# Carried columns of the convolutions copied by GpSimd out of SBUF, instead of by ScalarE out of PSUM

## The chip, the cores and the metric

The kernel runs on the 8 cores of one Trainium2 chip. Each core takes one prompt sequence of 2048 positions and 16 sample sequences of 4 positions, with all weights. The metric is the device time in microseconds of the slowest core.

## What is computed

The reference is one layer of a hybrid decoder: a SwiGLU block, a mixer, a second SwiGLU block. Only the mixer matters here. Its input projection feeds two branches, and both begin with a causal depthwise convolution over four positions, whose last three inputs are carried to the next stretch of the sequence and are returned as outputs.

```python
def causal_conv(x, buf, w, b):
    L = x.shape[1]
    xc = jnp.concatenate([buf.astype(x.dtype), x], axis=1)
    y = xc[:, 0:L] * w[0]
    for k in range(1, CONV_W):
        y = y + xc[:, k:k + L] * w[k]
    return y + b, xc[:, -(CONV_W - 1):]

def mixer(u, pos, rg_h0, rg_buf, ssd_h0, ssd_buf, p):
    proj = u @ p['w_in']
    rg_x, rg_g, z, xbc, dt_raw, g_rg, g_ssd = jnp.split(proj, cuts, axis=-1)
    rg_xc, rg_buf_new = causal_conv(rg_x, rg_buf, p['rg_conv_w'], p['rg_conv_b'])
    h, rg_h_new = rg_lru(rg_xc, ...)
    xbc_c, ssd_buf_new = causal_conv(xbc, ssd_buf, p['ssd_conv_w'], p['ssd_conv_b'])
    xbc_c = jax.nn.silu(xbc_c.astype(f32))
    ...
```

## The kernel before

The program of each engine is written out by hand, and every dependency is a wait on a counter of the engine that does the work (`PEd`, `ACTd`, `DVEd`, `PLd`, for TensorE, ScalarE, VectorE and GpSimd). Each engine works strictly in the order of its own program. The layer runs as three phases: the first SwiGLU block until about 677 us, the mixer until about 2110 us, then the ends of the sample states, and the second SwiGLU block.

The mixer is a loop over 40 units. A prompt unit is 512 positions (a tile) of one of 8 channel groups: four tiles make 32 units. The last 8 units hold the 64 sample positions (16 sequences of 4). The loop is pipelined over stages: in stage `i` the four engines work on unit `u = i` (projections and convolutions), on unit `v = i - 1` (gates, decay, and the chunks of the SSD scan) and on unit `w = i - 2` (the end of the recurrence and the normalised output). In some stages the merge of the finished tile (`MP`) and its output rows (`OE`, `OL`, `OM`) are worked in.

Each unit has five projections with a convolution: `rgx`, `x0`, `x1`, `B` and `C`, for k = 0 to 4, counted through as j = 5u + k. TensorE writes each into one of four PSUM banks in rotation (`pbank`); a bank may be written again once its last reader has set the key `("took", name, u)`. For each projection this follows:

- ScalarE's `evict(u, k, "wk")` (line 973) copies the bank into one of two SBUF buffers, `WK[j % 2]`, behind room for a prefix of 3 columns (48 in a sample unit, 3 for each of 16 sequences). It waits for the taps of projection j - 2, which read the same buffer.
- ScalarE's `evict(u, k, "tap")` (line 980) writes the bank, scaled by the fourth weight and with the bias added, into `xc`. This is the biased eviction.
- GpSimd's `cin(u, k)` (line 1844) copies the carried columns of the tile before (`CARR`, `CARX`; `RGCs`, `XBCs` for samples) into the prefix of `WK`. This is the prefix copy. It too waits for the taps of j - 2.
- ScalarE (line 982) then copies the last columns of the bank into the same carried columns, for the next tile. This is the carried copy. It must wait for the prefix copy, which still reads the old ones, and it is the last reader of the bank.
- VectorE's `taps(u, k)` (line 1392) adds the other three weights' products, three operations that read `WK` and `xc`.

GpSimd's other work in a stage is, in its order: `xdd` and `scd` of the scan, `yrg` (lines 1936, 1937), `xdt` (line 1888), `rsy` (lines 1704, 1706), then a prefix copy, `scd` and `stb` (lines 1883, 1873), `xcb`, which casts the RG input for TensorE's gates (line 1851), further prefix copies with `stb` and `scd` between them, and after the last prefix copy `mu1` (the square of the decay, line 1910), the merge sum `mt` (line 1954), `clamp` (line 1915) and `umu` (line 1926). At the end of a stage it issues DMAs that cast the weights of later phases.

## Time and profile before

| | us |
|---|---|
| median of 3 runs | 2962.08 (2959.61 to 2966.97) |
| the profiled execution | 2966.2 |
| its span, slowest core (core 1) | 2965.2 |
| spans of the other cores | 2933.1 to 2961.2 |
| the mixer in that span | about 677 to 2110 |

The span runs from the first to the last instruction of the slowest core. The chain of work that ended last is followed back from the last instruction, at each step to what released it. A wait in a row is the idle time of an engine just before an instruction, with the instruction that ended it; the releaser is inferred, so where two instructions end close together the later one is named even if the earlier one was the cause. ScalarE's instructions overlap: the next one starts a little before the one ahead has ended.

### The profile page before, as it was taken

To read this page: it belongs to the slowest core of one execution; us is meant where nothing else is said; L and a number is where in the kernel's file an instruction comes from. 1 tells how busy PE (TensorE), PEld (TensorE's weight loads), DVE (VectorE), ACT (ScalarE), POOL (GpSimd) and SP (SyncE) were. 2 spreads that over 40 slices of the span, in tenths; PEclk is the share of its full clock that TensorE was granted. 3 is DMA by queue.
4 is the path that set the end of the run, shared out by engine and by line. 5 is a ranking of instruction groups with operands and counts; after the bars stand their busy time and mean duration, and the time that the engine had idled before them with its cause. 6 is when DMAs were issued, how large, how long until landed. Compare 5 with 4: busy or idle time off the path is not lost.

```text
span 2965.2 us, 48807 instructions; the slowest of 8 cores (2933.1 to 2965.2 us)
## 1 busy us (share of the span) xinstructions
PE 2321.5 (78%) x14378; PEld 1231.1 (42%) x14378; DVE 1440.6 (49%) x2334; ACT 1327.1 (45%) x2625; POOL 907.5 (31%) x1333
## 2 busy tenths in 40 slices
PE   6689796956777888788887898677356348999998
PEld 3234343423444444444444444433244223444444
DVE  1132322125998867876786777734344402322222
ACT  2132222125787866766776767655322122222211
POOL 4221111024765655544554554512000000000100
PEclk9889998978998999989998999889776568999999
DMA  9966635387974555542453422445487235201201
GB/s 176 173 96 83 104 61 106 40 146 116 147 171 97 115 135 139 139 136 86 126 148 102 157 98 87 141 167 196 145 240 222 94 121 185 72 29 58 75 22 50
DMA packets 287373, 356.18 MB, mean 120 GB/s; under 512 B 125686, under 2 KB 221950, under 8 KB 280540
## 3 DMA queue, kind: packets, MB, share of 16 engines
q1 hardware_dynamic: 130460, 288.49, 29.3%
q0 software_dynamic: 156656, 64.56, 20.5%
q8 instruction: 124, 2.03, 0.3%
q14 instruction: 133, 1.09, 0.1%
HBM read 366.25 MB, written 98.04 MB: 157 GB/s over the span
## 4 chain that ended last, share of the span: by engine, by line
PE 49%; DMA 14%; DVE 14%; issue 10%; ACT 6%; POOL 4%; SPq 1%; DVEq 1%; another core or an unknown queue 0%; ACTq 0%; POOLq 0%
PE bank L424 9%; PE bank L427 8%; PE bank L472 7%; PE bank L452 6%; PE bank L630 4%; DVE arena L1392 4%; DMA arena<-sss 2%; DMA arena<-mscr 2%; DMA arena<-xp 2%; PE bank L602 2%; DMA arena<-wd 2%; DMA xms<-arena 1%; PE bank L612 1%; PE bank L488 1%; PE bank L620 1%
## 5 line engine op out<-in xcount | busy, mean ns | idle before, releaser
L1392 DVE SCALAR_TENSOR_TENSOR arena<-arena 128x512 f32<-128x512 f32 (+1 forms) x600 | 501.3, 835 | 123.4 <-ACT arena L982 59.2
L472 PE MATMUL bank<-arena 128*128 128x512 bf16 (+1 forms) x1920 | 417.1, 366 | 132.2 <-DVE arena L1498 43.5
L1363 DVE TENSOR_TENSOR arena<-arena,bank 128x512 bf16<-128x512 f32 x176 | 120.7, 687 | 533.1 <-PE bank L427 503.2
L424 PE MATMUL bank<-arena 128*128 128x512 bf16 x1408 | 341.1, 386 | 30.8 <-DVE arena L1334 7.4
L452 PE MATMUL bank<-arena 128*128 128x512 bf16 (+1 forms) x1496 | 341.6, 388 | 20.4 <-DMA arena<-wd 20.4
L427 PE MATMUL bank<-arena 128*128 128x512 bf16 x1408 | 333.7, 380 | 0.0
L918 ACT ACTIVATE arena<-bank 128x512 f32<-128x512 f32 x176 | 104.7, 597 | 488.4 <-PE bank L424 488.3
L472 PEld LDWEIGHTS bank<-arena 128*128 128x128 bf16 x1920 | 165.7, 103 | 322.7 <-issue 191.5
L452 PEld LDWEIGHTS bank<-arena 128*128 128x128 bf16 (+1 forms) x1496 | 147.7, 100 | 199.5 <-issue 37.8
L1704 POOL TENSOR_SCALAR rs<-ss 128x1 f32<-128x1 f32 (+2 forms) x134 | 33.9, 253 | 614.6 <-ACT arena L860 481.3
L424 PEld LDWEIGHTS bank<-arena 128*128 128x128 bf16 x1408 | 135.7, 99 | 192.5 <-issue 43.8
L427 PEld LDWEIGHTS bank<-arena 128*128 128x128 bf16 x1408 | 138.3, 98 | 168.2 <-issue 3.8
L1888 POOL TENSOR_TENSOR arena<-arena 128x1024 bf16<-128x1024 bf16 x64 | 135.6, 2119 | 117.5 <-ACT arena L1030 95.1
L630 PE MATMUL bank<-arena 128*128 128x512 bf16 (+1 forms) x640 | 137.6, 376 | 21.1 <-ACT arena L1012 18.5
L1321 DVE SCALAR_TENSOR_TENSOR arena<-arena,rs 128x1024 bf16<-128x1024 f32 (+1 forms) x34 | 43.4, 1283 | 219.0 <-POOL rs L1706 159.1
L980 ACT ACTIVATE arena<-bank,arena 128x512 f32<-128x512 f32 (+1 forms) x200 | 142.1, 710 | 4.7 <-DVE arena L1434 4.0
L488 PE MATMUL bank<-arena 128*128 128x256 bf16 (+1 forms) x1088 | 133.7, 276 | 0.6 <-ACT arena L982 0.6
L1498 DVE SCALAR_TENSOR_TENSOR arena<-arena,bank 128x512 f32<-128x512 f32 (+1 forms) x80 | 47.2, 589 | 163.3 <-PE bank L630 76.2
L973 ACT ACTIVATE arena<-bank 128x512 f32<-128x512 f32 (+1 forms) x200 | 105.4, 527 | 42.6 <-PE bank L472 40.2
L1407 DVE TENSOR_TENSOR arena<-arena 128x512 bf16<-128x512 f32 x128 | 101.4, 801 | 31.2 <-ACT arena L1043 23.3
L1043 ACT ACTIVATE arena<-bank 128x512 f32<-128x512 f32 x128 | 77.7, 607 | 85.0 <-PE bank L524 80.0
L488 PEld LDWEIGHTS bank<-arena 128*128 128x128 bf16 (+1 forms) x1088 | 106.0, 100 | 19.6 <-issue 3.6
(246 smaller groups left out, 4029.1 us busy)
## 6 DMA issues: line engine op xcount, KB each, us to landing
arena<-uscr SPq DMA_DIRECT2D x160, 512.0 KB, 6.3
arena<-mscr SPq DMA_DIRECT2D x40, 1280.0 KB, 8.0
arena<-x SPq DMA_DIRECT2D x46, 512.0 KB, 4.2
x<-arena SPq DMA_DIRECT2D x32, 512.0 KB, 6.4
o_sss<-arena SPq DMA_DIRECT2D x16, 1024.0 KB, 6.2
arena<-xp SPq DMA_DIRECT2D x30, 512.0 KB, 5.2
uscr<-win POOLq DMA_DIRECT2D x48, 256.0 KB, 7.4
arena<-w2s SPq DMA_DIRECT2D x22, 512.0 KB, 12.8
```

The lines of the kernel that those rows point to most:

```text
L424: ins = pe.matmul(pg[:, :], F["WG"][j][:, k, o:o + 128], F["XNT"][:, k, :], start=k == 0, stop=k == 7)
L427: ins = pe.matmul(pu[:, :], F["WU"][j][:, k, o:o + 128], F["XNT"][:, k, :], start=k == 0, stop=k == 7)
L452: ins = pe.matmul(ps[0:P, :], H[:, fc, c0:c0 + P], F["WD"][fc // 2][:, fc % 2, half * 512:(half + 1) * 512], start=fc == 0, stop=fc == 21)
L472: ins = pe.matmul(p[:, 0:t.T], slot[:, k * 256 + off:k * 256 + off + 128], X[:, k, 0:t.T], start=k == 0, stop=k == 7)
L488: ins = pe.matmul(p[0:P, s * 256:(s + 1) * 256], X[:, k, c0:c0 + P], slot[:, k * 256:(k + 1) * 256], start=k == 0, stop=k == 7)
L630: ins = pe.matmul(p[:, 0:T_], w[:, 2048 + k * 128:2176 + k * 128], YS[:, k, 0:T_], start=k == 0, stop=k == 15)
L918: a.activation(out=F["SG"][fc % 2], in_=BANK[2 * (fc % 2)][:, :], func=AF.Silu).then_inc(*ACTd.up(("sg", ph, t, fc)))
L973: a.activation(out=wk[:, 3 * sh:3 * sh + T_], in_=ps[:, 0:T_], func=AF.Copy).then_inc(*ACTd.up(("wk", j)))
L980: a.activation(out=xc[:, 0:T_], in_=ps[:, 0:T_], func=AF.Identity, scale=w3, bias=b).then_inc(*ACTd.up(("tap3", j)))
L1363: v.tensor_tensor(out=F["HT"][:, fc, :], in0=F["SG"][fc % 2], in1=BANK[2 * (fc % 2) + 1][:, :], op=ALU.mult).then_inc(*DVEd.up(("ht", ph, ...
L1392: v.scalar_tensor_tensor(out=xc[:, 0:T_], in0=wk[:, kk * sh:kk * sh + T_], scalar=PF[:, base + kk:base + kk + 1], in1=xc[:, 0:T_], op0=ALU ...
L1888: return g.tensor_tensor(out=X.rearrange("p s (h d) -> p s h d", h=4), in0=XSR.rearrange("p s (h d) -> p s h d", h=4), in1=bc(W[t.i % 2][: ...
```

## The change

ScalarE's carried copy goes. GpSimd gets a new step, `cout(u, k)`, which copies the same values from the last columns of `WK[j % 2]`, where line 973 has put the projection, into the carried columns. It waits for its own engine's prefix copy and for ScalarE's eviction into `WK`. ScalarE's next eviction into the same buffer, that of projection j + 2, now waits for this copy as well as for the taps. The key `("took", name, u)`, which frees the bank, moves to the biased eviction. The wait of ScalarE for the prefix copy goes. The five new copies stand in GpSimd's program just ahead of the prefix copies of k = 1 to 4, and, for k = 4, at the end of the stage ahead of the DMA issues.

```diff
@@ evict(u, k, part)
             if part == "wk":
                 a.wait_ge(*PEd.at(name, u))
                 if j >= 2:
                     a.wait_ge(*DVEd.at("taps", j - 2))
+                    a.wait_ge(*PLd.at("car", j - 2))
...
-            a.activation(out=xc[:, 0:T_], in_=ps[:, 0:T_], func=AF.Identity, scale=w3, bias=b).then_inc(*ACTd.up(("tap3", j)))
-            a.wait_ge(*PLd.at("cin", j))
-            a.activation(out=car[:, 0:3 * sh], in_=ps[:, T_ - 3 * sh:T_], func=AF.Copy).then_inc(*ACTd.up(("car", j), ("took", name, u)))
+            a.activation(out=xc[:, 0:T_], in_=ps[:, 0:T_], func=AF.Identity, scale=w3, bias=b).then_inc(*ACTd.up(("tap3", j), ("took", name, u)))
@@ cin(u, k)
                 if t.i:
-                    g.wait_ge(*ACTd.at("car", j - 40))
+                    g.wait_ge(*PLd.at("car", j - 40))
...
+        def cout(u, k):
+            t, gg = UNITS[u]
+            T_, sh = t.T, t.nseq
+            j = 5 * u + k
...
+            g.wait_ge(*PLd.at("cin", j))
+            g.wait_ge(*ACTd.at("wk", j))
+            g.tensor_copy(car[:, 0:3 * sh], WK[j % 2][:, T_:T_ + 3 * sh]).then_inc(*PLd.up(("car", j)))
@@ mixer(), the order of GpSimd's work in a stage
                 if u is not None:
+                    cout(u, 0)
                     cin(u, 1)
...
                     xcb(u)
+                    cout(u, 1)
                     cin(u, 2)
...
                 if u is not None:
+                    cout(u, 2)
                     cin(u, 3)
...
                 if u is not None:
+                    cout(u, 3)
                     cin(u, 4)
...
                     mt(tm, dc)
                 if u is not None:
+                    cout(u, 4)
                     if i < 5:
                         cast_mixer(ci)
```

On GpSimd, in the middle of a prompt stage, this stands in a row before. L1844 is the prefix copy, L1883 and L1873 are `scd` and `stb`, L1851 is `xcb`, L1704 and L1706 are `rsy`:

```order
L1704 TENSOR_SCALAR rs<-ss 128x4 [waits act_done,pool_done]
L1706 TENSOR_TENSOR rs<-rs,nhalf 128x4 [waits pool_done]
L1844 COPY arena<-arena 128x3 [waits dve_done]
L1883 TENSOR_TENSOR arena<-arena 128x256 [waits dve_done]
L1873 CAST arena<-arena 128x256 [waits dve_done,pe_done]
L1851 CAST arena<-arena 128x512 [waits dve_done,pe_done]
L1844 COPY arena<-arena 128x3 [waits dve_done]
L1873 CAST arena<-arena 128x256 [waits dve_done,pe_done]
L1844 COPY arena<-arena 128x3 [waits dve_done]
L1883 TENSOR_TENSOR arena<-arena 128x256 [waits dve_done]
```

At the same place of the changed kernel, L1854 is the new copy, L1841 the prefix copy, L1893 and L1883 are `scd` and `stb`, L1861 is `xcb`:

```order
L1701 TENSOR_SCALAR rs<-ss 128x4 [waits act_done,pool_done]
L1703 TENSOR_TENSOR rs<-rs,nhalf 128x4 [waits pool_done]
L1854 COPY arena<-arena 128x3 [waits pool_done,act_done]
L1841 COPY arena<-arena 128x3 [waits dve_done]
L1893 TENSOR_TENSOR arena<-arena 128x256 [waits dve_done]
L1883 CAST arena<-arena 128x256 [waits dve_done,pe_done]
L1861 CAST arena<-arena 128x512 [waits dve_done,pe_done]
L1854 COPY arena<-arena 128x3 [waits pool_done,act_done]
L1841 COPY arena<-arena 128x3 [waits dve_done]
L1883 CAST arena<-arena 128x256 [waits dve_done,pe_done]
L1854 COPY arena<-arena 128x3 [waits pool_done,act_done]
L1841 COPY arena<-arena 128x3 [waits dve_done]
```

A new copy, with a wait for ScalarE, now stands ahead of each prefix copy, and so ahead of the `scd` and `stb` behind it.

On ScalarE, this is the middle of a prompt stage before, from the exponential of a chunk (L1043) through the evictions of `x0` (L973, L980, L982) and the gate (L1051) to the next eviction and the row scaling (L1085):

```order
L1043 ACTIVATE arena<-bank4 128x512 [waits pe_done,dve_done]
L973 ACTIVATE arena<-bank0 128x512 [waits pe_done,dve_done]
L980 ACTIVATE arena<-bank0,arena 128x512 [waits act_done]
L982 ACTIVATE arena<-bank0 128x3 [waits pool_done]
L1051 ACTIVATE arena<-bank3,arena 128x512 [waits dve_done,pe_done]
L973 ACTIVATE arena<-bank1 128x512 [waits pe_done,dve_done]
L1085 ACTIVATE arena<-arena,rs 128x256 [waits pool_done,pe_done]
```

In the changed kernel (L1040, L972, L979, L1048 and L1082 are the same operations):

```order
L1040 ACTIVATE arena<-bank4 128x512 [waits pe_done,dve_done]
L972 ACTIVATE arena<-bank0 128x512 [waits pe_done,dve_done,pool_done]
L979 ACTIVATE arena<-bank0,arena 128x512 [waits act_done]
L1048 ACTIVATE arena<-bank3,arena 128x512 [waits dve_done,pe_done]
L972 ACTIVATE arena<-bank1 128x512 [waits pe_done,dve_done,pool_done]
L1082 ACTIVATE arena<-arena,rs 128x256 [waits pool_done,pe_done]
```

The 128x3 copy with its wait for GpSimd is gone, and both evictions into `WK` have a wait for GpSimd added.

## Rows read from the trace of the kernel before

**Rows 1.** the page: busy time by engine, and the engines' shares of the chain
```profile
PE 2321.5 (78%) x14378; PEld 1231.1 (42%) x14378; DVE 1440.6 (49%) x2334; ACT 1327.1 (45%) x2625; POOL 907.5 (31%) x1333
PE 49%; DMA 14%; DVE 14%; issue 10%; ACT 6%; POOL 4%; SPq 1%; DVEq 1%; another core or an unknown queue 0%; ACTq 0%; POOLq 0%
```

**Rows 2.** busy us by engine in three stretches (start:end, length, then each engine)
```profile
677.00:940.00 263.00, 200.94 (x1421) 113.76 (x1421) 224.88 (x310) 202.15 (x386) 179.25 (x221) 0.92 0.83 141
940.00:1840.00 900.00, 761.54 (x5021) 420.42 (x5022) 669.40 (x956) 627.35 (x1212) 471.73 (x596) 0.94 0.43 122
1840.00:2110.00 270.00, 189.90 (x1272) 99.02 (x1269) 134.74 (x318) 159.04 (x392) 77.30 (x165) 0.86 0.41 146
```

**Rows 3.** ScalarE's groups: line, shapes, count, busy us, mean ns, idle before
```profile
L982 ACT ACTIVATE arena<-bank 128x3 f32<-128x3 f32 x160 | 29.9, 187 | 2.5 <-POOL arena L1844 2.5
L982 ACT ACTIVATE arena<-bank 128x48 f32<-128x48 f32 x40 | 8.4, 211 | 4.7 <-POOL arena L1844 4.7
```

**Rows 4.** ScalarE in order of time: start us, us, line, operation, [idle before]
```profile
1129.31 0.78 ACT L980 ACTIVATE arena<-bank,arena 128x512 f32<-128x512 f32 x1
1129.97 0.18 ACT L982 ACTIVATE arena<-bank 128x3 f32<-128x3 f32 x1
1130.03 0.71 ACT L1051 ACTIVATE arena<-bank,arena 128x512 f32<-128x512 f32 x1
1130.59 0.63 ACT L973 ACTIVATE arena<-bank 128x512 f32<-128x512 f32 x1
1136.18 0.62 ACT L973 ACTIVATE arena<-bank 128x512 f32<-128x512 f32 x1
```

**Rows 5.** line 982 (carried copy): what it waited for, who waited for it
```profile
  POOL arena L1844: 7.2, 10
  PE bank L472: 18.6, 8
  PE bank L602: 1.7, 3
```

**Rows 6.** a sample unit in order of time, ScalarE and TensorE
```profile
1963.47 0.43 ACT L980 ACTIVATE arena<-bank,arena 128x64 f32<-128x64 f32 x1
1964.46 0.21 ACT L982 ACTIVATE arena<-bank 128x48 f32<-128x48 f32 x1 [0.56 <-POOL arena L1844]
1964.81 1.46 PE L602 MATMUL bank<-arena 128*128 128x512 bf16 x6 [0.55 <-ACT arena L982]
```

**Rows 7.** GpSimd's groups: the prefix copies of line 1844, by shape
```profile
L1844 POOL COPY arena<-arena 128x3 f32<-128x3 f32 x160 | 48.9, 306 | 84.5 <-DVE arena L1392 84.4
L1844 POOL COPY arena<-arena 128x48 f32<-128x48 f32 x40 | 9.9, 248 | 11.0 <-DVE arena L1392 11.0
```

**Rows 8.** GpSimd's waits: engine line, waited for, us in total, times, longest
```profile
POOL arena L1888 <- ACT arena L1030: 95.1, 24, 6.4
```

**Rows 9.** GpSimd in order of time in the same unit as rows 4
```profile
1128.99 0.18 POOL L1844 COPY arena<-arena 128x3 f32<-128x3 f32 x1
1133.28 0.66 POOL L1851 CAST arena<-arena 128x512 bf16<-128x512 f32 x1 [2.73 <-PE bank L537]
1138.51 0.51 POOL L1844 COPY arena<-arena 128x3 f32<-128x3 f32 x1 [3.06 <-DVE arena L1392]
```

**Rows 10.** VectorE's taps in order of time, one with a GpSimd copy beside it
```profile
1115.21 2.47 DVE L1392 SCALAR_TENSOR_TENSOR arena<-arena 128x512 f32<-128x512 f32 x3
1116.04 0.20 POOL L1844 COPY arena<-arena 128x3 f32<-128x3 f32 x1
1131.00 2.46 DVE L1392 SCALAR_TENSOR_TENSOR arena<-arena 128x512 f32<-128x512 f32 x3
```

**Rows 11.** the third unit in order of time: prefix copy, then the first tap
```profile
741.14 0.20 POOL L1844 COPY arena<-arena 128x3 f32<-128x3 f32 x1
741.51 6.00 DVE L1392 SCALAR_TENSOR_TENSOR arena<-arena 128x512 f32<-128x512 f32 x1 [1.93 <-POOL arena L1844]
```

**Rows 12.** VectorE's groups: the 512-column taps of line 1392
```profile
L1392 DVE SCALAR_TENSOR_TENSOR arena<-arena 128x512 f32<-128x512 f32 x480 | 460.8, 960 | 98.6 <-ACT arena L982 47.4 <-POOL arena L1844 2.4 <-DVE arena L1392 0.9
```

More of the change, by code:

```diff
@@ L963, in evict @@
                 w3, b = PF[:, PF_RGCW + cidx * 4 + 3:PF_RGCW + cidx * 4 + 4], PF[:, PF_RGCB + cidx:PF_RGCB + cidx + 1]
-                car = RGCs[:, g, :] if t.sample else CARR[:, g, :]
             else:
@@ L967, in evict @@
                 w3, b = PF[:, PF_SCW + cidx * 4 + 3:PF_SCW + cidx * 4 + 4], PF[:, PF_SCB + cidx:PF_SCB + cidx + 1]
-                car = XBCs[:, cidx, :] if t.sample else CARX[:, cidx, :]
             if part == "wk":
@@ L1844, in cin @@
             g.tensor_copy(WK[j % 2][:, 0:3 * sh], car[:, 0:3 * sh]).then_inc(*PLd.up(("cin", j)))
+        def cout(u, k):
+            t, gg = UNITS[u]
+            T_, sh = t.T, t.nseq
+            j = 5 * u + k
+            cidx = (gg, 2 * gg, 2 * gg + 1, 16 + gg, 24 + gg)[k]
+            if t.sample:
+                car = RGCs[:, gg, :] if k == 0 else XBCs[:, cidx, :]
+            else:
+                car = CARR[:, gg, :] if k == 0 else CARX[:, cidx, :]
+            g.wait_ge(*PLd.at("cin", j))
+            g.wait_ge(*ACTd.at("wk", j))
+            g.tensor_copy(car[:, 0:3 * sh], WK[j % 2][:, T_:T_ + 3 * sh]).then_inc(*PLd.up(("car", j)))
         def xcb(u):
```

## The prediction

> **What bounds the kernel now.** I read the page first, then a table by stretches, then the instruction groups of ScalarE and GpSimd, and last single stretches in order of time. Of the chain that ended last, 49% is TensorE, 14% VectorE, 14% DMA, 10% issue, 6% ScalarE and 4% GpSimd [rows 1]. The edit touches the mixer only, 677 to 2110 us. By stretches no engine is full there: in the first prompt tile (677 to 940) VectorE is busy 224.88 of 263 us and bounds the loop; in the other three tiles TensorE has 761.54 of 900 us, VectorE 669.40 and ScalarE 627.35; in the sample units nobody is above 189.90 of 270 us [rows 2]. So the loop of units hands the lead back and forth, and ScalarE's part in the chain is small for its load: 6% of 2965 us is 178 us, out of 1327.1 us busy, or 13%. That ratio is what I price ScalarE's savings by.
>
> **What goes from ScalarE.** 200 copies go: 160 of 128x3 (29.9 us busy) and 40 of 128x48 (8.4 us busy) [rows 3]. Busy time overstates them, since ScalarE overlaps one instruction with the next: the copy at 1129.97 lets the next instruction start at 1130.03, and it ends 0.06 us after the biased eviction ahead of it (1129.31 + 0.78 = 1130.09, against 1130.15) [rows 4]. So a prompt copy holds ScalarE for 0.06 us, together 160 x 0.06 = 9.6 us; a sample copy lies between 0.06 and its 0.211 us, 2.4 to 8.4 us together, of which I take 4. Its wait for the prefix copy goes too: 7.2 us in 10 cases [rows 5]. That is 21 us of ScalarE time, the ceiling if ScalarE led everywhere. At 13% it is 2.8 us.
>
> **What TensorE gets.** The projection's PSUM bank is now free when the biased eviction ends. TensorE waited for the carried copy 18.6 us in 8 cases at a projection and 1.7 us in 3 at a merge [rows 5]. In the prompt tiles only the 0.06 us per case goes, since the bank still waits for the eviction ahead: 8 x 0.06 = 0.5 us. In the sample units the case is another: there the copy sat 0.56 us waiting for GpSimd and TensorE stood 0.55 us behind it [rows 6]. The eviction ahead ended at 1963.47 + 0.43 = 1963.90, the copy at 1964.67; 0.77 us earlier covers the whole wait, three times: 1.7 us. Part of it is the same time as ScalarE's wait above, so I count 2.8 + 0.5 + 1.7, less about 1 for that: 4 us gained. Bounds of this side: 0 (all of it falls into another wait) and 21 us.
>
> **What GpSimd gets.** The nearest rows are its own prefix copies, same shapes, SBUF to SBUF: 0.306 us mean for 128x3 and 0.248 us for 128x48 [rows 7]. So 160 x 0.306 + 40 x 0.248 = 58.8 us more, on an engine busy 907.5 us of the span [rows 1]. It is in order, so each copy delays all behind it until GpSimd next waits anyway. It does so three times in a stage: for the x rows that ScalarE brings out of PSUM (95.1 us in all, 24 times) [rows 8], for TensorE's gate ahead of the cast of the RG input (2.73 us in the unit at 1128 us), and for the taps ahead of the last prefix copy (3.06 us there) [rows 9]. The copy of projection C falls before the first of these waits, that of rgx before the second, those of x0, x1 and B before the third. Copies of 0.31 to 0.93 us vanish in each. Behind the copy of rgx stand the prefix copy of x0 and SCD and STB of the next chunk. x0's taps start at 1131.00 [rows 10] on a prefix that was there at 1129.17 [rows 9], so even 0.64 us more leaves 1.2 us. The copy of B also waits for B's eviction: at 1136.18 + 0.62 = 1136.80 [rows 4] it is there 1.7 us before the last prefix copy at 1138.51 [rows 9]. So it costs nothing there. Where a tile begins or TensorE holds B back, this wait is longer, but next in the queue behind that prefix copy is the square of the decay, which needs ScalarE's decay, and that comes after B's eviction on ScalarE in any case.
>
> Where it isn't covered: the copy of C, at the end of a stage, stands ahead of the weight casts and the next unit's first prefix copy. In the third and fourth unit VectorE waited for that prefix copy, the first time 1.93 us, at 741.51 after the copy at 741.14 [rows 11]; 2.4 us in all [rows 12]. These two get 0.2 to 0.51 us later each: 0.4 to 1.0, I take 0.7 us lost. In the sample units the copy of x0 pushes the prefix copy of x1 by about a mean copy, 0.25 us [rows 7]; ScalarE no longer waits for that one, only VectorE's taps do.
>
> **The added wait.** ScalarE's first eviction of a projection now waits for GpSimd's copy of the projection two before. Tightest is x1, which needs the copy of rgx: GpSimd could start it at 1128.99 [rows 9], it ends 0.18 to 0.51 us later, GpSimd's signal takes 0.17 us (741.14 + 0.20 to 741.51) [rows 11], so 1129.34 to 1129.67, and the eviction of x1 began at 1130.59 [rows 4]. That leaves 0.9 to 1.2 us. Queued behind it on ScalarE would be the row scaling of the last unit and the exponentials that TensorE needs. Cost taken: 0; if the cover is gone, see the rival.
>
> **VectorE's side.** Three taps take 2.46 us with GpSimd idle at 1131.00 and 2.47 us at 1115.21 with a 128x3 prefix copy at 1116.04 in their midst [rows 10]. So a small copy costs VectorE nothing, and it is GpSimd that waits when it comes second (0.51 us at 1138.51 instead of 0.18) [rows 9]. The Trainium skill, SBUF — State Buffer, section "Who interferes with whom", states that a VectorE instruction with two SBUF inputs and a GpSimd instruction that reads SBUF exclude each other, and the second to issue blocks until the first is through. By that rule every copy that comes first takes its time from VectorE, the third rival below. The trace agrees on GpSimd's side (the 0.51 us), and not on VectorE's (2.47 against 2.46 us).
>
> What does cost VectorE is a run of GpSimd's long operations: one tap took 6.00 us behind them [rows 11]. Over all, 480 taps at 0.960 us [rows 12] against a third of 2.46, 0.82 [rows 10], make 480 x 0.14 = 67 us or more lost to such overlap. The copies shift GpSimd's long operations by some tenths, so a few per cent of this can go either way: 5 us each way in the range, 0 in the sum.
>
> **The sum.** -4 + 0.7 = -3.3 us, so 2962 us of span and 2963 for the profiled run, whose own time of 2966.2 us lies 4.1 us above the median of the runs, 2962.08. Against the median that is 2959 us, a change of 0.1%. A measurement of this kernel can tell about 0.3%, 9 us, from no change, so I forecast no difference.
>
> **Rivals.**
> Slower, GpSimd's queue becomes the bound: if GpSimd reaches the copy of rgx later than at 1128.99, or its copy and the one behind it each sit behind a VectorE instruction, the 0.9 us of cover at x1's eviction can be used up, and from there each tenth is paid in every unit. With one mean copy a unit it is 32 x 0.31 = 10 us, and the gain of 3 us is gone as well, so 2959 + 3 + 10 = 2972 us. All five copies uncovered would be 49 us. For it: GpSimd is in order and has a 0.51 us copy in the rows already. Against it: 0.9 us is what remains after one such copy. Chance 0.11.
> Faster, ScalarE leads more than the chain says: at 900 us x 70% load it is close to the others [rows 2], and the chain names one engine at a time. With 60% of the 21 us on the path, 12 us go: 2950 us. For it: the sample units, where bank, copy and prefix were one chain. Against: in the first tile VectorE is busy 224.88 of 263 us and leads. Chance 0.12.
> The port costs VectorE the copy: 160 x 0.18 = 29 us of VectorE time; VectorE's 14% of the chain is 415 us of its 1440.6 us busy, 29%, so +8 us, or 2967 us, and up to 29 us more if it leads everywhere. The pair 2.46 and 2.47 us speaks against it. Chance 0.04, half of it above 0.3%.
> The change does what it says but nothing follows is my forecast itself, 0.73.
>
> **The numbers.** Likeliest 2959 us. Its own range is 2953 to 2966 (5 us of shifted overlap and the spread of the terms). The 8-in-10 range takes in the faster case at 2950 and the slower one at 2972: 2949 to 2972, with the worst of both left out. Faster by over 0.3%: 0.12. Slower: 0.11 + 0.02 = 0.13. Within: 0.75.
>
> **What would show it.** Right: ScalarE's groups lack the two copies and its busy time falls by some 38 us, GpSimd's rises by some 59 us; no idle time of ScalarE's first eviction is put down to a GpSimd copy; the merge matmuls in the sample units lose their 0.55 us; the prefix copies still wait for the taps, but less. Wrong: ScalarE waits at the first eviction for GpSimd, VectorE's taps wait for a prefix copy in most units, or the mean of 0.960 us of a tap moves by more than 0.02 us.

## The result, and the profile after

| | before | after |
|---|---|---|
| median, us | 2963.16 (11 runs) | 2953.12 (11 runs) |
| ratio of the times, with its 95% interval | | 0.9967 (0.9954 to 0.9980) |
| the profiled execution, us | 2966.2 | 2952.4 |
| its span, slowest core, us | 2965.2 (core 1) | 2951.3 (core 4) |

The changed kernel is 0.33% faster, 9.8 us of the 2962.08 us. That lies inside the predicted range, and on the line that the prediction drew between "no difference" and "faster" (0.3%). A second measurement of the same two kernels (below) gave 0.9955 (0.9934 to 0.9977). So there is a gain of some 10 to 13 us where 3 were forecast. The chip is in some executions in a slower state, in which one or both halves of its cores are granted a lower clock; the ratios here and below leave these out, and where the profile was of one (the kernel with the copy of `rgx` behind `stb`, with 0.88 on cores 0 to 3), rows and counts are from cores 4 to 7.

The page of the changed kernel, busy time by engine and shares of the chain, against [rows 1]:

```profile
PE 2297.7 (78%) x14146; PEld 1236.9 (42%) x14378; DVE 1430.1 (48%) x2334; ACT 1314.0 (45%) x2425; POOL 958.7 (32%) x1533
PE 49%; DMA 13%; DVE 12%; issue 11%; ACT 8%; POOL 5%; SPq 2%; DVEq 1%; ACTq 0%; another core or an unknown queue 0%; POOLq 0%
```

ScalarE lost 200 instructions but only 13.1 us of busy time, since most of each copy lay under its neighbours: 0.066 us a copy. GpSimd gained 51.2 us. VectorE, whose program is unchanged, lost 10.5 us. That is the row to follow.

The groups of instructions of the changed kernel, columns as in [rows 3]: the new copy (L1854), the prefix copy (L1841, [rows 7]), the taps (L1389, [rows 12]), and one that the prediction didn't name, VectorE's product of the decay with the C·B block for a chunk, `w(v, s)` (L1404 after, L1407 before); its row of before stands in the second fence:

```profile
L1854 POOL COPY arena<-arena 128x3 f32<-128x3 f32 x160 | 51.7, 323 | 47.8 <-ACT arena L972 47.3 <-POOL arena L1955 0.3 <-POOL arena L1841 0.2
L1841 POOL COPY arena<-arena 128x3 f32<-128x3 f32 x160 | 49.2, 308 | 29.4 <-DVE arena L1389 29.0 <-DVE arena L1449 0.2 <-issue 0.2
L1389 DVE SCALAR_TENSOR_TENSOR arena<-arena 128x512 f32<-128x512 f32 x480 | 461.2, 961 | 100.0 <-ACT arena L979 33.0 <-POOL arena L1883 14.4 <-POOL arena L1841 2.3
L1404 DVE TENSOR_TENSOR arena<-arena 128x512 bf16<-128x512 f32 x128 | 93.8, 741 | 33.2 <-ACT arena L1040 20.0 <-PE bank L472 6.6 <-ACT arena L972 3.0
```

```profile
L1407 DVE TENSOR_TENSOR arena<-arena 128x512 bf16<-128x512 f32 x128 | 101.4, 801 | 31.2 <-ACT arena L1043 23.3 <-ACT arena L973 3.1 <-PE bank L472 1.3
```

The taps are as long as before (0.961 us), and so are the prefix copies. The 128 products are 7.6 us shorter. To find which, I took the time of each unit, from ScalarE's first eviction of one `rgx` to that of the next, as the median of the eight cores. In tiles 1 to 3, units 10, 14, 22 and 28 (plain units below) are shorter by the same 0.41 or 0.42 us (unit 10: 33.84 to 33.42; unit 14: 34.26 to 33.84), and units 12, 20 and 30 by 2.3, 2.1 and 1.8. Inside unit 10 the two kernels run alike to 0.02 us until one instruction. GpSimd, then VectorE, in order of time, before:

```profile
1013.13 0.18 POOL L1844 COPY arena<-arena 128x3 f32<-128x3 f32 x1
1013.27 1.05 POOL L1883 TENSOR_TENSOR arena<-arena 128x256 f32<-128x256 f32 x1
1013.15 1.72 DVE L1407 TENSOR_TENSOR arena<-arena 128x512 bf16<-128x512 f32 x2
1014.79 0.68 DVE L1498 SCALAR_TENSOR_TENSOR arena<-arena,bank 128x512 f32<-128x512 f32 x1
```

and after:

```profile
1009.92 0.18 POOL L1854 COPY arena<-arena 128x3 f32<-128x3 f32 x1
1010.05 0.64 POOL L1841 COPY arena<-arena 128x3 f32<-128x3 f32 x1
1010.65 1.07 POOL L1893 TENSOR_TENSOR arena<-arena 128x256 f32<-128x256 f32 x1
1009.95 1.30 DVE L1404 TENSOR_TENSOR arena<-arena 128x512 bf16<-128x512 f32 x2
1011.17 0.68 DVE L1495 SCALAR_TENSOR_TENSOR arena<-arena,bank 128x512 f32<-128x512 f32 x1
```

The pair of products takes 1.30 us instead of 1.72. Before, `scd(v, 1)` (L1883) was issued 0.12 us behind VectorE's first product and so stood ahead of the second, which took 1.09 us. After, the new copy goes first, the prefix copy behind it sits 0.64 us behind the first product, `scd(v, 1)` starts at 1010.65 instead of (aligned) 1010.07, and the second product, issued before it, takes 0.68. The 0.42 us passes to the merge operation (L1498, L1495), whose PSUM bank TensorE waits for, and to the whole unit.

The waits of the new copy in the changed kernel (who waited for it; us, times) show the added wait of ScalarE, once:

```profile
  DVE arena L1508: 4.4, 1
  PE bank L554: 3.4, 7
  DVE arena L1429: 2.1, 3
  ACT arena L972: 0.2, 1
```

So two theories. **P**, order on the port that VectorE and GpSimd share: the small copy moves `scd(v, 1)` behind VectorE's second product, and that is the gain of the prompt tiles. **A**, the edit's face value: ScalarE's time and the earlier release of the banks.

### The profile page after: what moved, and what is told of

Same layout as the page of the kernel before. It is cut to its first block, busy times and chain, and to the rows that moved or that the text cites. A ratio compares the mean times of both kernels' runs of the same rounds, so it can differ in the third digit from the quotient of the medians.

```text
span 2951.3 us, 48973 instructions; the slowest of 8 cores (2924.9 to 2951.3 us)
## 1 busy us (share of the span) xinstructions
PE 2297.7 (78%) x14146; PEld 1236.9 (42%) x14378; DVE 1430.1 (48%) x2334; ACT 1314.0 (45%) x2425; POOL 958.7 (32%) x1533
## 3 DMA queue, kind: packets, MB, share of 16 engines
q14 instruction: 137, 1.12, 0.1%
## 4 chain that ended last, share of the span: by engine, by line
PE 49%; DMA 13%; DVE 12%; issue 11%; ACT 8%; POOL 5%; SPq 2%; DVEq 1%; ACTq 0%; another core or an unknown queue 0%; POOLq 0%
PE bank L424 9%; PE bank L427 8%; PE bank L452 6%; PE bank L472 6%; PE bank L630 4%; DVE arena L1389 3%; DMA arena<-mscr 2%; DMA arena<-xp 2%; PE bank L602 2%; PE bank L488 2%; DMA arena<-wd 2%; PE bank L612 1%; DVE arena L1614 1%; DMA arena<-sss 1%; PE bank L620 1%
## 5 line engine op out<-in xcount | busy, mean ns | idle before, releaser
L1389 DVE SCALAR_TENSOR_TENSOR arena<-arena 128x512 f32<-128x512 f32 (+1 forms) x600 | 501.7, 836 | 125.2 <-ACT arena L979 38.7
L472 PE MATMUL bank<-arena 128*128 128x512 bf16 (+1 forms) x1831 | 396.5, 360 | 132.6 <-DVE arena L1495 36.4
L424 PE MATMUL bank<-arena 128*128 128x512 bf16 x1362 | 332.2, 385 | 33.5 <-DVE arena L1331 8.2
L452 PE MATMUL bank<-arena 128*128 128x512 bf16 (+1 forms) x1463 | 337.7, 387 | 22.3 <-DMA arena<-wd 20.4
L427 PE MATMUL bank<-arena 128*128 128x512 bf16 x1388 | 334.2, 382 | 1.2 <-issue 0.2
L918 ACT ACTIVATE arena<-bank 128x512 f32<-128x512 f32 x176 | 104.5, 596 | 489.9 <-PE bank L424 489.9
L630 PE MATMUL bank<-arena 128*128 128x512 bf16 (+1 forms) x632 | 134.6, 374 | 21.5 <-ACT arena L1009 18.5
L979 ACT ACTIVATE arena<-bank,arena 128x512 f32<-128x512 f32 (+1 forms) x200 | 141.6, 708 | 4.7 <-DVE arena L1431 4.0
L972 ACT ACTIVATE arena<-bank 128x512 f32<-128x512 f32 (+1 forms) x200 | 104.7, 524 | 46.1 <-PE bank L472 33.9
L1495 DVE SCALAR_TENSOR_TENSOR arena<-arena,bank 128x512 f32<-128x512 f32 (+1 forms) x80 | 47.3, 591 | 154.8 <-PE bank L630 76.0
L998 ACT ACTIVATE arena<-arena 128x512 bf16<-128x512 f32 (+1 forms) x160 | 85.3, 548 | 59.6 <-PE bank L561 54.8
L1893 POOL TENSOR_TENSOR arena<-arena 128x256 f32<-128x256 f32 x128 | 111.5, 871 | 0.5 <-DVE arena L1438 0.3
```

What stands on the lines that cost most here:

```text
L424: ins = pe.matmul(pg[:, :], F["WG"][j][:, k, o:o + 128], F["XNT"][:, k, :], start=k == 0, stop=k == 7)
L427: ins = pe.matmul(pu[:, :], F["WU"][j][:, k, o:o + 128], F["XNT"][:, k, :], start=k == 0, stop=k == 7)
L452: ins = pe.matmul(ps[0:P, :], H[:, fc, c0:c0 + P], F["WD"][fc // 2][:, fc % 2, half * 512:(half + 1) * 512], start=fc == 0, stop=fc == 21)
L472: ins = pe.matmul(p[:, 0:t.T], slot[:, k * 256 + off:k * 256 + off + 128], X[:, k, 0:t.T], start=k == 0, stop=k == 7)
L630: ins = pe.matmul(p[:, 0:T_], w[:, 2048 + k * 128:2176 + k * 128], YS[:, k, 0:T_], start=k == 0, stop=k == 15)
L972: a.activation(out=wk[:, 3 * sh:3 * sh + T_], in_=ps[:, 0:T_], func=AF.Copy).then_inc(*ACTd.up(("wk", j)))
```

## The experiments

All ratios are against the kernel before on the same chip. The diffs are shortened. Those of the useless copy and of the added waits are against the kernel before, the others against the changed kernel.

**Twice one side alone.** First a useless GpSimd copy added to the kernel before:

```diff
+    DUM = a.get([128, 8])
...
 evict(u, k, "wk"):
+                if j >= 2 and (j - 2) % 5 == 0 and not UNITS[(j - 2) // 5][0].sample:
+                    a.wait_ge(*PLd.at("dum", j - 2))
+        def dout(u, k):
...
+            g.wait_ge(*PLd.at("cin", j))
+            g.wait_ge(*ACTd.at("wk", j))
+            g.tensor_copy(DUM[:, 0:3 * sh], WK[j % 2][:, T_:T_ + 3 * sh]).then_inc(*PLd.up(("dum", j)))
 mixer():
+                    if not t.sample:
+                        dout(u, 0)
                     cin(u, 1)
```

> The kernel before, with all five carried copies still on ScalarE; GpSimd gets one extra copy of 128x3 numbers per prompt unit (32 in all), which reads the SBUF copy of the rgx projection and writes to a scratch tile that nobody reads, at the place where the changed kernel copies the columns of rgx: ahead of the copy-in of x0. It does no useful work. Theory P (order on the port shared by VectorE and GpSimd): the extra copy pushes GpSimd's scaling of the state, scd(v,1), behind VectorE's second product w*p (1.09 us before, 0.68 us after), and this alone is the gain of the prompt tiles. It expects -0.3 to -0.4 us per unit in tiles 1 to 3, none of the three units that are 2 us longer, so 2954 to 2957 us (ratio 0.997 to 0.998). Theory A (the gain is ScalarE's 21 us of copies and the earlier release of the PSUM banks): nothing of that is in this kernel, so 2963 us or more (ratio 1.000 to 1.001).

Measured: 0.9984 (0.9966 to 1.0002). Plain units are at 33.42 (unit 10) and 33.84 (unit 28), units 13 and 27 at -0.49 and -0.32, as in the changed kernel, with all of ScalarE's copies in place. Unit 12 was 36.1 us on all eight cores here, as on six of them before, and so tile 1 kept its time (304.3 us against 304.6). The profile answers for P; the ratio alone would not.

Second, the changed kernel with one of five copies given back to ScalarE:

```diff
 mixer():
                 if u is not None:
-                    cout(u, 0)
                     cin(u, 1)
...
 evict(u, k, "tap"), k == 0 alone:
+                a.wait_ge(*PLd.at("cin", j))
+                a.activation(out=car[:, 0:3 * sh], in_=ps[:, T_ - 3 * sh:T_], func=AF.Copy).then_inc(*ACTd.up(("car", j), ("took", name, u)))
```

> The changed kernel, with the columns of rgx alone copied by ScalarE out of the PSUM bank as before (40 of the 200 copies); the other four stay on GpSimd. Theory P: without the copy of rgx on GpSimd the product w*p of VectorE is again 1.09 us, and the prompt tiles lose their gain; what is left is that of the sample units (about 2 us) with the loss in tile 0: 2960 to 2963 us, ratio 0.999 to 1.000. Theory A: four fifths of ScalarE's relief are still there, so about -8 us: 2955 us, ratio 0.997.

Measured: 0.9999 (0.9979 to 1.0018). Four fifths of ScalarE's relief bring nothing that shows in the prompt tiles.

Third, no copy at all, so that the carried columns stay as they were loaded and the results are not the reference's:

```diff
-                    a.wait_ge(*PLd.at("car", j - 2))
...
-                    cout(u, 0)
...
-                    cout(u, 4)
```

> The kernel before without any copy of the carried columns: ScalarE's 200 copies are gone, GpSimd has none in their place, and the bank is free after the biased eviction. The carried columns are thus not updated, and the convolutions start each tile with the columns that were loaded. It is ScalarE's side of the change and the PSUM side, without GpSimd's. Theory P: nearly nothing in the prompt tiles (within 0.1 us per unit), the sample units gain 2 to 3 us, in all 2959 to 2962 us, ratio 0.999 to 0.9995. Theory A: the full -10 us and a little more, since GpSimd's cost is gone: 2950 to 2953 us, ratio 0.9955 to 0.9967.

Measured: 1.0000 (0.9985 to 1.0016). Units 14, 21, 22 are within 0.01 us of before. So A is worth nothing there. In the sample units 35 to 37 it seems to pay: 67.21 us together against 69.26. One plain unit did gain, unit 10 (-0.42), and shows the mechanism without any copy. GpSimd's `rsy` (L1702) happened to wait 0.44 us for VectorE, everything behind it came late, and VectorE's pair of products (L1403) took 1.29 us:

```profile
1008.45 1.03 POOL L1702 TENSOR_TENSOR rs<-rs,nhalf 128x4 f32<-128x4 f32 x1 [0.44 <-DVE arena L1437]
1009.45 0.47 POOL L1838 COPY arena<-arena 128x3 f32<-128x3 f32 x1
1009.89 1.06 POOL L1890 TENSOR_TENSOR arena<-arena 128x256 f32<-128x256 f32 x1
1009.19 1.29 DVE L1403 TENSOR_TENSOR arena<-arena 128x512 bf16<-128x512 f32 x2
```

Fourth, GpSimd's side alone, ScalarE's copies put back beside GpSimd's:

```diff
-            a.activation(out=xc[:, 0:T_], ...).then_inc(*ACTd.up(("tap3", j), ("took", name, u)))
+            a.activation(out=xc[:, 0:T_], ...).then_inc(*ACTd.up(("tap3", j)))
+            a.wait_ge(*PLd.at("cin", j))
+            if j:
+                a.wait_ge(*ACTd.at("took", NAMES[(k - 1) % 5], u if k else u - 1))
+            a.activation(out=DUM[:, 0:3 * sh], in_=ps[:, T_ - 3 * sh:T_], func=AF.Copy).then_inc(*ACTd.up(("took", name, u)))
```

> The changed kernel, with ScalarE's 200 copies out of the PSUM banks put back beside GpSimd's: they write to a scratch tile, wait for the copy-in as before, and the bank is free only after them. It is GpSimd's side of the change alone. Theory P: the prompt tiles keep their -0.3 to -0.4 us per unit, only the gain of the sample units is lost: 2954 to 2957 us, ratio 0.997 to 0.998. Theory A: no gain is left, and GpSimd's 200 copies cost something: 2963 to 2966 us, ratio 1.000 to 1.001.

Measured: 0.9972 (0.9951 to 0.9992). The gain of the prompt tiles stands with none of ScalarE's work removed; sample units 35 to 37 have none (70.13 us).

**Order without a copy.** A wait moves `scd(v, 1)` in the kernel before:

```diff
                 if vp:
+                    g.wait_ge(*DVEd.at("w", v, 0))
                     scd(v, 1)
                     stb(v, 1)
```

> The kernel before with one wait more and no operation more or less: GpSimd's scaling scd(v,1) waits until VectorE's first product w(v,0) has ended, so that it starts at about 11.6 us of a plain unit, where the changed kernel has it, and not at 11.0. Theory P (order on the shared port is the whole gain of the prompt tiles): VectorE's second product falls from 1.09 to 0.68 us, the plain units of tiles 1 to 3 (10, 14, 22, 28) go from 33.84 (34.26) to 33.42 (33.84) us, and the longer units 12, 20, 30 are gone: 2954 to 2957 us, ratio 0.997 to 0.998. A rival P2 (the gain needs the small copy itself, as something that VectorE passes, and not a later scd): no gain, ratio 1.000. Theory A (ScalarE and banks): ratio 1.000.

Measured: 0.9996 (0.9979 to 1.0014), a miss: the ratio shows no gain. `scd(v, 1)` moved from 10.99 to 11.77 us of unit 10 and the product fell from 1.09 to 0.68, as expected, but only in half of the units: in every second one the first product ends long before and the wait is empty. The profile also caught 22 of 48 units in the long form that goes with TensorE's lower clock (last section), so its tiles 1 to 3 are as long as before.

**Same copies, another place.** The changed kernel, one line moved:

```diff
-                    cout(u, 0)
                     cin(u, 1)
                 if vp:
                     scd(v, 1)
                     stb(v, 1)
                 if u is not None:
+                    cout(u, 0)
                     xcb(u)
```

> The changed kernel with GpSimd's copy of the rgx columns moved from ahead of the copy-in of x0 to behind stb(v,1), ahead of xcb(u): the same 200 copies on GpSimd, ScalarE relieved as in the changed kernel, but scd(v,1) is no longer pushed. Theory P: scd(v,1) starts at 11.0 us of a plain unit again, the second product is 1.09 us, and the gain of the prompt tiles is lost; ratio 0.999 to 1.001, plain units 33.84 us. Theory A: the place does not matter, ratio 0.9967, plain units 33.42 us.

Measured: 1.0014 (0.9997 to 1.0031): the whole gain is gone, with the same instructions on the same engines. GpSimd and VectorE in unit 10, core 6:

```profile
999.11 0.18 POOL L1841 COPY arena<-arena 128x3 f32<-128x3 f32 x1
999.25 1.05 POOL L1893 TENSOR_TENSOR arena<-arena 128x256 f32<-128x256 f32 x1
1001.05 0.18 POOL L1854 COPY arena<-arena 128x3 f32<-128x3 f32 x1
999.13 1.72 DVE L1404 TENSOR_TENSOR arena<-arena 128x512 bf16<-128x512 f32 x2
```

The two pairs take 1.05 and 1.72 us, as before. It is the sharpest answer to A: all of ScalarE's relief is in this kernel.

**The copy of C.** Where tile 0's time goes:

```diff
                 if u is not None:
                     cin(u, 0)
+                if 0 < i <= NU:
+                    cout(i - 1, 4)
...
                 if u is not None:
-                    cout(u, 4)
                     if i < 5:
                         cast_mixer(ci)
```

> The changed kernel with GpSimd's copy of the C columns moved behind the copy-in of the next unit's rgx (so in the first five units behind the casts too). It asks where the 1.9 us of tile 0 go. If the copy of C ahead of the casts and of the copy-in is the cause (the price of 0.3 to 0.5 us that the prediction gave it), tile 0 loses at most 0.5 us instead of 1.9, and the whole is 1 to 1.5 us faster than the changed kernel: ratio 0.9960 to 0.9965. If tile 0's loss comes from other collisions on the port, it stays within 0.5 us of 1.9, ratio 0.9967.

Measured: 0.9975 (0.9949 to 1.0002), from few runs. By units it is clear for one: unit 2 is 0.95 us longer than before in both profiles of the changed kernel, and 0.14 here. It is not the only way to lose that time: in the kernel with the wait for `w(v, 0)`, where the copy of C is ScalarE's, unit 2 is 0.90 us longer too. As for the 1.9 us of tile 0 it can't be settled: the later kernels whose tile 0 is that of before were 0.5 to 1.6 us longer there as well.

**A mixture.** ScalarE's copies and the wait of the fifth run in tiles 1 to 3, GpSimd's copies in the sample units:

```diff
                 if vp:
+                    if v >= 8:
+                        g.wait_ge(*DVEd.at("w", v, 0))
                     scd(v, 1)
 evict(u, k, "tap"):
+            a.wait_ge(*PLd.at("cin", j))
+            if t.sample:
+                return
+            a.activation(out=car[:, 0:3 * sh], ...)
 cout(u, k):
+            if not t.sample:
+                return
```

> A version made of the parts that the first four runs favour: in the prompt tiles ScalarE copies the columns as before and scd(v,1) waits for the first product w(v,0) from tile 1 on; in the sample units GpSimd copies them as in the changed kernel. Theory P: tiles 1 to 3 gain 10 to 11 us as in the changed kernel, tile 0 is that of before (0), the sample units gain 0.7 to 2.3 us: -11 to -13 us, ratio 0.9955 to 0.9963, and GpSimd has 160 copies less than in the changed kernel. Theory A: only the sample units gain, ratio 0.9992 to 0.9998.

Measured: 0.9995 (0.9981 to 1.0009), a miss too, in part for the same reason: units 10, 14, 22, 28 gain 0.42 us, units 11, 19, 21, 27 between 0 and 0.25.

Why they don't is seen in unit 11. There the second product waits for ScalarE's exponential (L1040 after, L1043 before) and starts 1.4 us after the first has ended. In the changed kernel VectorE's product (L1404) and GpSimd's `scd` (L1893) meet like this:

```profile
1043.85 0.69 DVE L1404 TENSOR_TENSOR arena<-arena 128x512 bf16<-128x512 f32 x1 [1.39 <-ACT arena L1040]
1043.94 1.07 POOL L1893 TENSOR_TENSOR arena<-arena 128x256 f32<-128x256 f32 x1
```

and before like this:

```profile
1047.48 1.12 DVE L1407 TENSOR_TENSOR arena<-arena 128x512 bf16<-128x512 f32 x1 [1.40 <-ACT arena L1043]
1047.44 0.60 POOL L1883 TENSOR_TENSOR arena<-arena 128x256 f32<-128x256 f32 x1
```

GpSimd was 0.04 us ahead before, and is 0.09 us behind after. That turns 1.12 us into 0.69.

**Only the two useful parts of the change**, 24 copies of `rgx` and the sample units, 64 of 200:

```diff
+        def on_gp(jj):
+            return (jj // 5 >= 8 and (jj % 5 == 0 or UNITS[jj // 5][0].sample))
 evict(u, k, "tap"):
+            if on_gp(j):
+                return
+            a.wait_ge(*PLd.at("cin", j))
+            a.activation(out=car[:, 0:3 * sh], ...)
 cout(u, k):
+            if not on_gp(5 * u + k):
+                return
```

> GpSimd copies the rgx columns alone, and only from tile 1 on (24 prompt units, one copy each), and all five in the sample units; the other 136 copies of the prompt tiles stay on ScalarE as before. It holds the two copies that pushed scd(v,1) and the relief of the sample units, and leaves out what GpSimd got for nothing. Theory P: tiles 1 to 3 as in the changed kernel (-0.42 us in each plain unit, the second units of a pair too, since the copy pushes scd(v,1) there as well), tile 0 within 0.5 us of before, samples as in the changed kernel: -11 to -12 us, ratio 0.9958 to 0.9967, no slower than the changed kernel with 136 fewer GpSimd copies. Theory A (ScalarE's time): 24 + 40 of 200 copies moved, about -3 us, ratio 0.999.

Measured: 0.9959 (0.9938 to 0.9981). And the changed kernel beside it:

> The changed kernel once more, unchanged, beside the two others on one chip, as the measure for them. The first measurement gave a ratio of 0.9967 (0.9954 to 0.998); 0.9955 to 0.9980 is expected of this one, and per unit the same numbers as in its first profile (33.42 us in unit 10, 33.84 us in unit 28).

Measured: 0.9955 (0.9934 to 0.9977). The two can't be told apart; the other 136 moved copies bring nothing that shows.

**The order alone, in both kinds of unit.** First

```diff
+                    if v >= 8:
+                        g.wait_ge(*DVEd.at("w", v, v % 2))
                     scd(v, 1)
```

> The kernel before, only that from tile 1 on scd(v,1) waits for VectorE's product w(v,0) in even units and for w(v,1) in odd ones; no operation is added or moved. The wait for w(v,0) alone did nothing in odd units (0.0 us in units 11, 13, 19, 21), since there w(v,0) has ended at 9.95 us, while scd(v,1) starts at 11.32 us and w(v,1) at 11.35 us. Theory P: w(v,1) now takes 0.69 us in odd units too, instead of 1.12, and these gain 0.3 to 0.45 us each like the even ones; tiles 1 to 3 in all -9 to -11 us, ratio 0.9965 to 0.9975. Against P: odd units stay at 0.0 us or lose, since scd(v,1) and stb(v,1) then come 0.6 us later than in the changed kernel; ratio 0.999 or more.

Measured: 0.9985 (0.9960 to 1.0010). My edit had the parity wrong: in window u, v is u - 1. So it waited for `w(v, 1)` in the even windows, where the gain stayed 0.41 us although `scd` now came at 12.38 us, and not in the odd ones. With the parity exchanged:

```diff
+                    if v >= 8:
+                        g.wait_ge(*DVEd.at("w", v, (v + 1) % 2))
                     scd(v, 1)
```

> The kernel before, only that from tile 1 on scd(v,1) waits for VectorE's product w(v,1) in the odd windows (11, 13, ... where v is even) and for w(v,0) in the even ones; no operation is added or moved. The run before this had the two exchanged: in the odd windows it waited for w(v,0), which ended long before, and w(v,1) stayed at 1.11 us there. Theory P: w(v,1) takes 0.69 us in the odd windows too, and units 11, 13, 19, 21, 27, 29 gain 0.3 to 0.45 us like the even ones, so the order on the port alone gives all of the changed kernel's gain in tiles 1 to 3: -10 to -12 us there but for tile 0 and the sample units, ratio 0.9955 to 0.9975. Against P: the odd windows stay at 0.0 us even with the product at 0.69 us, so that GpSimd's copy does more than move scd(v,1); ratio 0.998 or more.

Measured: 0.9927 (0.9901 to 0.9953). Units 11, 21 and 29 gain 0.42 to 0.43, 27 and 19 0.3, as in the changed kernel. VectorE's second product (L1407) and GpSimd's `scd` (L1883) in unit 11:

```profile
1041.72 0.69 DVE L1407 TENSOR_TENSOR arena<-arena 128x512 bf16<-128x512 f32 x1 [1.40 <-ACT arena L1043]
1042.62 0.61 POOL L1883 TENSOR_TENSOR arena<-arena 128x256 f32<-128x256 f32 x1 [0.90 <-DVE arena L1407]
```

GpSimd stands idle for 0.90 us, and the kernel is faster for it: one wait, no operation moved. Whether it beats the changed kernel too isn't shown. The two were not timed on one chip, and their intervals overlap. Much of the distance between 0.9927 and 0.9955 comes from the kernel before: of the executions that the ratios are of, its median was 2966.9 us on this chip and 2956.8 us beside the changed kernel, while the two faster kernels are near level, 2945.8 us with the wait and 2944.5 us for the changed kernel. Their profiles say the same (942.2 against 941.0 us in tiles 1 to 3).

**All runs by the one count.** Of the 24 windows 8 to 31, in how many does the second product take over 0.9 us (median core)? How long are the three tiles (median core)? And how many of 48 cases, units 12, 14, 20, 22, 28 and 30 on eight cores, are over 35.3 us long, where the others take 33.8 to 34.6? These three columns are of one execution of each kernel, the ratio is of all.

| kernel | long second products | tiles 1 to 3, us | long units, of 48 | ratio |
|---|---|---|---|---|
| before | 17 | 953.3 | 24 | 1 |
| no copies | 17 | 955.0 | 16 | 1.0000 |
| copy of `rgx` behind `stb` (four cores) | 17 | 955.2 | 13 of 24 | 1.0014 |
| `rgx` on ScalarE | 14 | 952.2 | 20 | 0.9999 |
| wait for w(v,0), all tiles | 9 | 953.3 | 22 | 0.9996 |
| mixture | 8 | 947.3 | 8 | 0.9995 |
| waits, parity wrong | 8 | 947.6 | 10 | 0.9985 |
| useless copy | 3.5 | 949.3 | 8 | 0.9984 |
| changed, ScalarE kept | 3 | 942.7 | 0 | 0.9972 |
| copy of C later | 1 | 941.7 | 0 | 0.9975 |
| `rgx` and samples only | 1 | 941.4 | 0 | 0.9959 |
| changed | 1 | 941.0 and 939.5 | 0 and 1 | 0.9967 and 0.9955 |
| waits, parity right | 0 | 942.2 | 1 | 0.9927 |

ScalarE's copies are there in some rows of either end, and so are GpSimd's. What sorts the table is the order of two instructions. The mixture's ratio of 0.9995 doesn't fit its 947.3 us; its profiled execution was the fastest of its eleven (2951.6 us, median 2959.1).

## Why the prediction was right or wrong

**ScalarE's relief, the main term (-2.8 us).** Its size in ScalarE time was right: 0.06 us a copy stood in the prediction, 0.066 is what the busy time lost (13.1 / 200). The 38 us announced as its sign was wrong by the prediction's own working, since it took the copies' own durations where it had just said that they overlap. What failed is the pricing, 13% of ScalarE's time as its share of the chain: without the copies plain prompt units were within 0.01 us of before. That ScalarE's tenths fell into its next wait there is the reading of this; no run follows the single waits.

**The banks (-0.5 and -1.7 us).** The eight waits at a projection were read wrongly as all in the prompt tiles. Five are (2.6 to 2.8 us each), three stand in the sample units (1.7 to 1.8 us each). The two of 2.78 us in tiles 2 and 3 are 2.72 after, the 0.06 us of the prediction, and the three of 2.62 us are no longer put down to ScalarE's eviction; nothing of it shows in the unit times. The three in the sample units are 0.10 us shorter. The merge matmul that had waited 0.55 us [rows 6] waits 0.22, for the tanh of the second gate (L1056) now, in the changed kernel:

```profile
1949.23 0.42 ACT L979 ACTIVATE arena<-bank,arena 128x64 f32<-128x64 f32 x1
1949.68 0.31 ACT L1056 ACTIVATE arena<-bank,arena 128x64 f32<-128x64 f32 x1
1950.24 1.67 PE L602 MATMUL bank<-arena 128*128 128x512 bf16 x7 [0.22 <-ACT arena L1056]
```

So 0.33 of the 0.55 us went in this unit. Units 35 to 37 together went from 69.26 to 66.95 us, 2.3 us, and to 67.21 in the kernel that has no copies at all, but units 35 and 36 differ by over 1 us between the cores of one execution: the kernel with the wait for `w(v, 0)`, whose copies in the sample units are those of before, has 67.90. Unit 37 is the firm part: 0.60 to 0.81 us shorter in every kernel in which its copies, or four of its five, left ScalarE, and as long as before or 0.37 us longer in all others. Part was given back: unit 32 is 1.56 us longer in both profiles of the changed kernel. It is 0.5 to 1.6 us longer in all other kernels too, but for two, the one without copies and the one with `rgx` on ScalarE; why wasn't tried.

**GpSimd's load (+58.8 us, hidden).** 51.2 us more, and hidden: the kernel with all 200 copies on GpSimd and all 200 on ScalarE is faster than before. **The copy of C (+0.7 us):** about right in size, and in place for the third unit (unit 2), which pays 0.95 and, with the copy behind the prefix copy, 0.14; the fourth is 0.57 longer in one profile of the changed kernel and 0.36 shorter in the other. **The added wait (0):** right, 0.2 us in one case.

**The port, "5 us each way in the range, 0 in the sum".** This is the step that failed. The mechanism was named, the row for it was at hand, and I set it to zero because I couldn't say its sign. The taps, which I looked at, didn't change (0.960 to 0.961 us). The products did, and they are no matter of chance: the loop repeats, so one order of two instructions repeats in 16 windows. I estimate what comes from it directly at 16 x 0.42 = 6.7 us (units 19, 27 and 29 gain 0.3 rather than 0.42). Another 5 us go along with it through TensorE's clock (24 long cases of 48 are 3 a core, 1.65 us each); that the short product is what spared TensorE the lower clock isn't shown, and the kernel with the wait for `w(v, 0)` has 22 long cases with 9 long products. Together 12 us; tiles 1 to 3 gain 12.3 (953.3 to 941.0), and the rest of the span takes back 2 to 3. The question to ask of the added copies was not "what do they cost?" but "what stands right behind them on GpSimd, what does VectorE run at that moment, and who is issued first, now and then?" The order of GpSimd's program in front of the prediction and VectorE's rows would have answered it: `scd(v, 1)` behind a copy that would wait.

The Trainium skill, SBUF — State Buffer, section "Who interferes with whom", says "Issue order, not op shape, decides who blocks." The rows agree: 0.04 us ahead or 0.09 us behind decides over 0.43 us. I had used that section to price a copy in front of a VectorE operation. It bore on the operation behind the copy.

**The rivals.** The time (2953.12 us) is near that of the "faster" rival (2950 us, chance 0.12), but not by its mechanism: ScalarE doesn't lead more than the chain says, it leads less. That the measured time lies in the stated range is in good part luck: it stands at the edge of the sum's own range (2953 to 2966), whose 5 us for the port were less than the 12 us that order and clock came to, and the wider range reached down for a rival that didn't happen. GpSimd's queue did not become the bound, and the taps didn't pay for the copies.

## What to carry to other kernels

A small operation put on an engine that shares a port with another is a change of order before it is a cost: look at the next long operation behind it and at what the other engine issues in the same half microsecond, in one period of the loop, since what happens there happens in all. If the trace of before shows a pair that is long in some periods and short in others (here 1.09 and 0.68 us), that difference times the count is what any edit near it can win or lose. And test a gain by taking its supposed cause away and keeping the rest; here a useless copy, a moved line and a single wait told what the share of the chain had hidden.

## What the runs showed of the hardware that was not expected

**A short delay goes with a clock drop.** Units of the same kind take 33.8 to 34.6 us or 1.65 us more, on some cores and not on others of one execution. In half of the 48 cases of the table they are long before, and in none or one in the kernels with at most three long second products. Unit 12 on core 1 is such a case. TensorE, in order of time, before: it waits 2.55 us for the bank behind the merge operation, and then its matmuls of 128 columns start 0.11 us apart.

```profile
1095.65 2.65 PE L472 MATMUL bank<-arena 128*128 128x512 bf16 x8 [2.55 <-DVE arena L1498]
1098.84 0.31 PE L557 MATMUL bank<-arena 128*128 128x128 bf16 x1
1098.95 0.31 PE L556 MATMUL bank<-arena 128*128 128x128 bf16 x1
```

After, the wait is 2.10 us and they start 0.05 to 0.06 us apart:

```profile
1090.97 1.89 PE L472 MATMUL bank<-arena 128*128 128x512 bf16 x8 [2.10 <-DVE arena L1495]
1093.08 0.22 PE L557 MATMUL bank<-arena 128*128 128x128 bf16 x1
1093.13 0.22 PE L556 MATMUL bank<-arena 128*128 128x128 bf16 x1
```

The granted clock says the same. In a row with the stretch, its length and each engine's busy time, PEclk is the third number from the end; before, then after:

```profile
1094.00:1098.00 4.00, 2.35 (x8) 0.97 (x9) 3.69 (x6) 3.08 (x8) 1.16 (x2) 0.83 1.05 383
1098.00:1102.00 4.00, 4.00 (x26) 2.35 (x25) 1.25 (x4) 1.32 (x4) 2.12 (x6) 0.75 1.00 399
```

```profile
1090.00:1094.00 4.00, 3.02 (x24) 1.74 (x24) 3.69 (x7) 2.97 (x7) 1.83 (x5) 1.00 1.07 414
1094.00:1098.00 4.00, 3.80 (x24) 1.77 (x22) 2.51 (x5) 3.67 (x7) 2.33 (x7) 1.00 1.00 408
```

Before, TensorE runs part of these 8 us at the lower of its two levels (1.2 instead of 2.4 GHz); after, it does not. The delay goes with the drop here and is not shown to cause it: in the kernel with the useless copy unit 12 was long on all eight cores, with a short product, and without copies it was long on none. What decides in a single case stays open. At 1.65 us each, these flips are a good part of the spread between profiles.

**Waiting can be free.** `scd(v, 1)` 1.4 us later than before (12.38 instead of 10.99 us of unit 10) cost nothing (unit 10 gained the same 0.41 us), and alone it took 0.61 us where it took 1.05 beside VectorE's product.
